# Low parts of two weight tiles in one VectorE operation, in a hybrid decoder block

**Profiler page.** One profiled execution on the slowest core, in us unless ns is written; L12 is line 12 of the kernel. 1 busy time (PEld: TensorE's weight loads), 2 busy tenths in 40 slices (PEclk: granted clock), 3 DMA queues, 4 the chain that ended last, 5 costly groups with the idle time before them and its releaser, 6 DMA issues.

```text
span 2808.7 us, 37118 instructions
## 1 busy us (share of the span) xinstructions
PE 2789.8 (99%) x12610; PEld 2315.4 (82%) x12610; DVE 2196.3 (78%) x2646; ACT 1427.5 (51%) x1662; POOL 12.5 (0%) x37
## 2 busy tenths in 40 slices
PE   9999999999999999999999999999999999999998
PEld 7888888888888888888888888888888888888886
DVE  6766766676678999999999777786868777886886
ACT  6443444344435665555555455454545445554554
POOL 1000000000000000000000000000000000000000
PEclk9999999999999999999999999999999999999999
DMA  7655555555555666666667666666767667767665
GB/s 240 189 179 173 178 179 179 177 178 175 177 183 186 196 208 199 207 198 202 204 201 217 202 216 206 207 215 190 222 205 216 199 217 210 239 210 225 220 215 202
DMA packets 417716, 564.52 MB, mean 201 GB/s; under 512 B 25825, under 2 KB 288594, under 8 KB 417618
## 3 DMA queue, kind: packets, MB, share of 16 engines
q1 hardware_dynamic: 417618, 563.25, 63.7%
HBM read 555.28 MB, written 7.86 MB: 200 GB/s over the span
## 4 chain that ended last, share of the span: by engine, by line
PE 98%; DVE 1%; DVEq 0%; DMA 0%; ACT 0%; issue 0%; SPq 0%; ACTq 0%
PE PS L1479 14%; PE PS L1481 14%; PE PS L1480 14%; PE QL L1617 13%; PE QL L1616 13%; PE QL L1615 13%; PE PS L1615 4%; PE PS L1617 4%; PE PS L1616 4%; PE QL L1523 1%; PE QL L1501 0%; PE QL L1519 0%; DMA XS<-in_x 0%; PE QL L1465 0%; DVEq L823 0%; PE PS L1501 0%
## 5 line engine op out<-in xcount | busy, mean ns | idle before, releaser
L844 DVE TENSOR_TENSOR QS<-RP,QS 128x1024 fp32r<-128x1024 f32 x452 | 550.2, 1224 | 382.9 <-ACT QS L523 369.4
L523 ACT ACTIVATE QS<-RP 128x1024 fp32r<-128x1024 f32 x420 | 444.9, 1060 | 635.5 <-PE PS L1481 622.2
L1615 PE MATMUL QL<-QS,U 128*128 128x512 f32 x1566 | 610.1, 390 | 0.0
L1617 PE MATMUL QL<-QS,U 128*128 128x512 f32 x1566 | 609.3, 389 | 0.0
L1616 PE MATMUL QL<-QS,U 128*128 128x512 f32 x1566 | 609.3, 389 | 0.0
L1479 PE MATMUL PS<-QS,U 128*128 128x512 f32 x1276 | 506.9, 397 | 0.2 <-DVE QS L844 0.2
L1481 PE MATMUL PS<-QS,U 128*128 128x512 f32 x1276 | 497.3, 390 | 0.0
L1480 PE MATMUL PS<-QS,U 128*128 128x512 f32 x1276 | 497.0, 389 | 0.0
L638 ACT ACTIVATE QS<-QF 128x1024 fp32r<-128x1024 f32 (+1 forms) x266 | 263.3, 997 | 370.0 <-DVE QF L1159 245.8
L1616 PEld LDWEIGHTS QL<-QS,U 128*128 128x128 f32 x1566 | 294.0, 188 | 61.1
L1617 PEld LDWEIGHTS QL<-QS,U 128*128 128x128 f32 x1566 | 293.9, 188 | 60.9
(11 more groups left out here) (263 smaller groups left out, 3014.3 us busy)
## 6 DMA issues: line engine op xcount, KB each, us to landing
RP<-in_w_in SPq DMA_DIRECT2D x1024, 256.0 KB
RP<-in_w_in SPq DMA_DIRECT2D x256, 512.0 KB
RP<-in_w_out SPq DMA_DIRECT2D x128, 512.0 KB
RP<-in_w_branch_a SPq DMA_DIRECT2D x64, 512.0 KB
RP<-in_w_branch_b SPq DMA_DIRECT2D x64, 512.0 KB
XR<-in_x SPq DMA_DIRECT2D x16, 256.0 KB, 4.2
XS<-in_x SPq DMA_DIRECT2D x7, 512.0 KB, 6.0
merged_rows<-GA SPq DMA_DIRECT2D x7, 512.0 KB, 6.2
```

Of the source, the lines that this page charges most:

```text
L523: act.activation(WS[s][:, :, 0:OW], RAW[s][:, :, :], ACT.Copy).then_inc(hi_ready, 1)
L844: dve.tensor_tensor(WS[s][:, :, OW:2 * OW], RAW[s][:, :, :], WS[s][:, :, 0:OW], ALU.subtract).then_inc(lo_ready, 1)
L1615: pe.matmul(bank, top, w[:, 0:OW], start=start, stop=False)
L1617: return pe.matmul(bank, low, w[:, 0:OW], start=False, stop=stop)
```

**Timings so far.**

- median of 3 runs: 2810.58 us (2809.85 to 2812.11)
- the profiled execution: 2810.44 us, span 2808.7 us
- TensorE busy: 2789.8 us (99%), granted clock 0.999
- VectorE busy: 2196.3 us (78%), 2646 instructions
- ScalarE busy: 1427.5 us (51%)
- DMA: 564.52 MB, mean 201 GB/s
- L1191, low parts in plain units: 304.9 us in 279 instructions, idle before them 3.5 us
- L1159, first sum of a unit "S": 151.6 us in 136 instructions, idle before them 95.5 us

**Task.**

```
u = rmsnorm(h, norm_w)
proj = einsum('btd,dc->btc', u, w_in)                  # 4096 x 24576
q, f, i, g, c_b, c_c, c_h, c_g, g_a, g_b = split(proj) # 8 of 2048, 2 of 4096
y_a = rmsnorm(hgrn2(q, f, i)) * silu(g)
y_b = (c_b * causal_conv(c_c * c_h, conv_w)) * silu(c_g)
merged = (sigmoid(g_a + bias_a) * (y_a @ w_branch_a)
          + sigmoid(g_b + bias_b) * (y_b @ w_branch_b))
h = h + merged @ w_out                                 # 4096 x 4096
out = rmsnorm(h, final_norm_w)
```

**Change tried.** In the three places where VectorE walks the units, a plain unit's two calls, one for each tile of 1024 columns, become one call that waits for both high parts, forms four blocks in one instruction (two where the run crosses the end of the slot ring) and then adds 2 to `lo_ready`. TensorE's and ScalarE's programs and the loads are unchanged.

```diff
-            def plain(plan, chunk0, u, h):
-
-                c = 2 * u + h
-                chunk, n, s = chunk0 + c, plan.first[u] + 2 * h, c % RING
-                dve.wait_ge(hi_ready, chunk + 1)
-                for q, count, done in runs(plan.off + n, 2):
-                    op = dve.tensor_tensor(QS[:, q:q + count, OW:2 * OW], RAW[s][:, done:done + count, :],
+            def plain(plan, chunk0, u):
+
+                c = 2 * u
+                chunk, n, s = chunk0 + c, plan.first[u], c % RING
+                dve.wait_ge(hi_ready, chunk + 2)
+                for q, count, done in runs(plan.off + n, 4):
+                    op = dve.tensor_tensor(QS[:, q:q + count, OW:2 * OW], RP[s // 2][:, done:done + count, :],
                                            QS[:, q:q + count, 0:OW], ALU.subtract)
-                op.then_inc(lo_ready, 1)
+                op.then_inc(lo_ready, 2)
...
-                        for h in range(2):
-                            plain(plan, chunk, u, h)
+                        plain(plan, chunk, u)
```

**Predicted.** TensorE was taken to set the end, with 98% of the chain of waits; VectorE's saving counted nothing, and 24 waits of 0.2 us added 4.8 us, giving 2815 us, range 2810 to 2825.

**Outcome.** Change in run time: +0.36%.

The changed kernel takes 2821.24 us (median of 6 runs, 2818.55 to 2823.31), the kernel before 2810.91 us (6 runs, 2809.85 to 2812.11). The ratio is 1.0036 with a 95% interval of 1.0026 to 1.0047: slower by 10.3 us by the medians. Its runs also spread more, 4.8 us against 2.3. The execution profiled took 2818.55 us, the fastest of the six, and its trace shows 8.1 us of the 10.3 (span 2816.8 against 2808.7 us).

What follows compares the result with a forecast made beforehand.

Steps and rivals of the forecast that it cites:

- VectorE's shorter work would gain nothing: One instruction fewer per plain unit saves VectorE 10 to 20 us over some 130 units, none of it on the path.
- one operation of 2048 columns takes 2.28 us: VectorE's merged subtraction: 1.04 ns a column plus some 150 ns an operation, so about 2.28 us.
- the place chosen as the example: Pair starting at 1001.29: merged operation ends near 1003.5, weight load starts at 1003.22, so TensorE waits about 0.3 us.
- the places named as at risk: After a convolution step or at a product's start: about three in each of eight products, 0.1 to 0.35 us each.
- The sum: TensorE's waits for the first tile's low part in convolution products: 24 x 0.2 = 4.8 us added.
- ScalarE's high parts are both done by then, so they add nothing: At the merged operation's start in plain units, both high parts are ready; waiting for them costs nothing.
- may lengthen a few waits: Loads of the first tile's buffer are issued 1 us later, which may lengthen a few waits; no size given.
- Little elsewhere: Outside the tight places of the eight products with a convolution, little time is added; no figure given.
- The way to the other side: Every tight place still fits and shorter VectorE work removes stage-boundary delays: near 2808 us; faster by over 0.2% had chance 0.03.

**Why the prediction was right on the direction and half the size.**

In each product ScalarE rounds a weight tile to its high part, VectorE subtracts that to get the low part, and TensorE needs both. The main cause of the 10.3 us: the merged operation ties the first tile's low part to the second tile, and TensorE, which has no slack of its own (98% of the chain that ended last in the kernel before), waits for it in places where VectorE is just in time. Three waits make this up: TensorE's for both low parts, 3.5 us alone; VectorE's for both high parts before it starts, 7.1 us with the first; and the load into the first tile's raw buffer, which is issued only after both low parts, 11.9 us with the other two. Two operations of 1024 columns with all the waiting of the merged one took 2822.67 us against 2810.78, as slow as the change itself (2821.24). Going back to two independent operations in 24 of the 129 plain units, those after a convolution step or at a product's start, brought 2813.59 us.

- That VectorE's shorter work would gain nothing was right. It became only 6.2 us lighter, less than the 10 to 20 us forecast: 122 instructions went, as 7 of the 129 merged units still need two, and the low parts of plain units fell by 8.2 us, the 0.07 us for each that had been forecast for back-to-back operations. The time rose by 10.3 us.
- That one operation of 2048 columns takes 2.28 us was right (2285 ns measured), and so were the place chosen as the example (unit 11 of the second convolution product: end forecast near 1003.5, seen at 1003.57; wait forecast about 0.3 us, seen 0.38) and the places named as at risk, three in each of the eight products. Of 24 such places 18 waited.
- The sum, 24 places at 0.2 us each = 4.8 us, was too small by half: 10.3 us was measured. The step that failed is "ScalarE's high parts are both done by then, so they add nothing", for which the prediction shows no row. At unit 3, the first plain unit that VectorE reaches inside a convolution product and one where ScalarE also works for the convolution, that was false in the kernel before already: the second high part ended at 960.65, after VectorE's pair had started at 960.21. With the change it ended at 960.11 while VectorE was free 0.47 us before. With TensorE made to wait for both low parts and nothing else, 3.5 us were added, near the 4.8 forecast from that mechanism alone, and TensorE waited 0.9 us before unit 3 in all; with VectorE's wait for both high parts as well, 7.1 us were added, and it waited 4.4 us there.
- The range, 2810 to 2825 us, held 2821.24, but by its width: more than half of the loss came from two terms that the sum put at nothing. The chances leaned the other way, 0.50 for a time within 0.2% and 0.47 for one slower by more; measured was 0.36% (0.26 to 0.47).
- That later loads "may lengthen a few waits" was right only in a way the sum didn't have. By themselves they cost 0.5 us (2811.33 against 2810.78, no measurable difference) and on top of TensorE's wait 1.2 us, which is not clear of the noise either, but on top of both waits 4.8 us. The reading that fits: a tile that lands late delays its high part, and only an operation that waits for that high part hands the delay on for both tiles. ScalarE waited for such tiles 10.0 us in 16 places with all three waits, 0.6 us in 1 place without the late load; and with the late load but VectorE's first half free to start, it waited 5.0 us in 15 places while VectorE's waits for high parts stayed at 3.6 us, against 18.6 us with all three.
- "Little elsewhere" was too low as well: with two independent operations again in the 24 places the kernel stayed 2.8 us above the kernel before, and the changed kernel's trace has seven waits, 3.0 us in all, after the convolution products. Some of these waits follow late tiles in the gate stages; how much of them is due to the late release is open.
- The way to the other side, that all places would fit and 2808 us come out, had 27 waits of 12.2 us against it in the trace.

**What to carry to other kernels.**

Merging two operations saves one fixed cost, 0.15 us here by the lengths of single operations but only 0.07 us for each instruction saved where neighbours overlap (8.2 us for 122). It moves the first result to the end of the second and the start of the first to the input of the last; when the consumer is the engine that sets the time, compare the end of the merged operation with the start of the consumer's first instruction, in the tightest place and not in a typical one, and start it there from the moment at which its last input is ready. List every signal that goes through the merged pair (consumer, the release of the source buffer, all inputs) and cost them together: here one cost 3.5 us alone, one 0.5 us, which can't be told from nothing, one was not tried alone, and all together cost 11.9. If merging is wanted, do it only in the units that have slack. With the merged operation in 105 of the 129 units, a few of which still waited, the kernel was slower than before by 0.1%; a choice that leaves those out too was not tried.

**What the runs showed of the hardware.**

A wait of TensorE costs less than the idle time listed before its weight load: 12.2 us of listed waits in 27 places delayed the loads behind them by 8.3 us and went with 8.1 us of span, and with two operations and all the waits 15.5 us in 33 places delayed them by 10.8. A load usually starts 0.04 us after the end of the one before, and the next load follows 0.11 us after the late one instead of 0.23. The release from VectorE's end to the weight load took 0.05 us (1003.57 to 1003.62).
